# A fused decoder block: second norm's tiles 1 to 3 turned by SyncE's transposing transfers instead of TensorE

**Profiler page.** How to read it: one execution, slowest core, us unless ns; L and a number is a source line. 1 busy time by engine, 2 the same in 40 slices (tenths; PEclk the granted TensorE clock), 3 DMA queues, 4 the chain that set the end, 5 groups by cost and what they waited for, 6 DMA issues and landing times.

```text
span 995.8 us, 18586 instructions; the slowest of 8 cores (993.2 to 995.8 us)
## 1 busy us (share of the span) xinstructions
PE 939.4 (94%) x5152; PEld 414.4 (42%) x5152; DVE 690.3 (69%) x1049; ACT 557.6 (56%) x765; POOL 28.7 (3%) x56
## 2 busy tenths in 40 slices
PE   1479999999999999999999999999999999999998
PEld 1234444444444434343434344444444444444443
DVE  1157959767857898987778788967645666665557
ACT  4068899899898998888888841441231111111110
POOL 4000000000000000000000000000000000000000
PEclk9679999999999999999999999999999999999999
DMA  9997202200632163155555577054054051300013
GB/s 182 167 211 169 86 2 43 44 1 1 149 72 56 63 164 66 28 86 85 86 85 86 85 161 243 20 88 83 2 85 80 6 86 25 61 1 2 23 76 157
DMA packets 15647, 80.09 MB, mean 80 GB/s; under 512 B 1728, under 2 KB 1856, under 8 KB 9920
## 3 DMA queue, kind: packets, MB, share of 16 engines
q0 software_dynamic: 7488, 50.33, 29.6%
q1 hardware_dynamic: 8064, 28.56, 8.3%
HBM read 118.73 MB, written 8.39 MB: 128 GB/s over the span
## 4 chain that ended last, share of the span: by engine, by line
PE 89%; DMA 4%; issue 2%; DVE 2%; ACT 2%; POOL 0%; DVEq 0%; ACTq 0%; SPq 0%; POOLq 0%
PE ps L1076 22%; PE ps L1064 22%; PE ps L999 8%; PE ps L1093 6%; PE ps L969 5%; PE ps L1043 5%; PE ps L1087 5%; PE ps L1124 4%; PE ps L1107 4%; DMA arena<-w_ada 3%; PE ps L986 3%; PE ps L1128 1%; PE ps L953 1%; DMA arena<-x 1%; PE ps L976 1%
## 5 line engine op out<-in xcount | busy, mean ns | idle before, releaser
L1076 PE MATMUL ps<-arena 128*128 128x512 bf16 x1024 | 228.7, 379 | 2.0 <-DVE arena L1415 2.0
L1064 PE MATMUL ps<-arena 128*128 128x512 bf16 x1024 | 228.9, 379 | 0.3 <-issue 0.3
L1442 DVE TENSOR_TENSOR arena<-arena 128x1024 bf16<-128x1024 f32 (+3 forms) x160 | 169.5, 1060 | 46.5 <-ACT arena L1249 45.6
L1222 ACT ACTIVATE arena<-ps 128x512 f32<-128x512 f32 x96 | 57.3, 597 | 242.8 <-PE ps L1064 242.8
L1234 ACT ACTIVATE arena<-ps 128x1024 f32<-128x1024 f32 (+3 forms) x160 | 143.4, 896 | 35.8 <-PE ps L1128 23.4
L1415 DVE TENSOR_TENSOR arena<-arena 128x512 bf16<-128x512 f32 x128 | 88.6, 692 | 98.6 <-ACT arena L1222 94.9
L1242 ACT ACTIVATE arena<-arena 128x1024 bf16<-128x1024 f32 (+3 forms) x160 | 148.9, 931 | 9.8
L1249 ACT ACTIVATE arena<-ps 128x1024 f32<-128x1024 f32 (+3 forms) x160 | 142.3, 889 | 16.0 <-PE ps L1093 15.2
L1076 PEld LDWEIGHTS ps<-arena 128*128 128x128 bf16 x1024 | 98.3, 98 | 122.7 <-issue 7.6
L1064 PEld LDWEIGHTS ps<-arena 128*128 128x128 bf16 x1024 | 98.5, 98 | 117.2 <-issue 3.1
L1422 DVE TENSOR_TENSOR arena<-ps,arena 128x512 f32<-128x512 f32 x128 | 88.4, 691 | 36.4 <-PE ps L1076 34.7
(11 more groups left out here) (92 smaller groups left out, 640.4 us busy)
## 6 DMA issues: line engine op xcount, KB each, us to landing
arena<-w_ff POOLq DMA_DIRECT2D x28, 1024.0 KB, 15.5
arena<-w_ada POOLq DMA_DIRECT2D x12, 1024.0 KB, 10.5
arena<-x SPq DMA_DIRECT2D x16, 512.0 KB, 7.1
out<-arena SPq DMA_DIRECT2D x15, 512.0 KB, 2.6
arena<-x SPq DMA_DIRECT2D x3, 2048.0 KB, 19.2
arena<-w_in POOLq DMA_DIRECT2D x4, 1024.0 KB, 56.6
arena<-w_out SPq DMA_DIRECT2D x8, 512.0 KB, 4.4
arena<-w_in POOLq DMA_DIRECT2D x4, 512.0 KB, 29.8
```

Source lines behind the costliest of these rows:

```text
L1064: last = pe.matmul(bank(BANK[g]), lhsT=ring[base + h][:, kc % 4, ffc * 128:(ffc + 1) * 128], rhs=h2T[t][:, kc, :], start=kc == 0, stop=kc ...
L1076: last = pe.matmul(bank(BANK[g]), lhsT=gT[s % 2][:, ffc, tbi * 128:(tbi + 1) * 128], rhs=ring[base + 2 + h][:, ffc % 4, fh * 512:(fh + 1) ...
L1442: dve.tensor_tensor(out=a_v[n % NA][:, :, qlo:512], in0=u_v[n % 4][:, :, qlo:512], in1=r_v[n % 2][:, :, qlo:512], op=ALU.mult).then_inc(v_ ...
```

**Timings so far.**

| | before |
|---|---|
| median of three runs | 997.18 us |
| profiled execution, its own time | 997.44 us |
| its span, slowest core (core 5) | 995.8 us |
| spans of the eight cores | 993.2 to 995.8 us |
| TensorE busy | 939.4 us, 94% |
| VectorE busy | 690.3 us, 69% |
| ScalarE busy | 557.6 us, 56% |
| TensorE's part of the chain that ended last | 89% |
| granted TensorE clock, mean | 0.984 |

**Computes.**

```python
h = modulate(rms_norm(x, norm1_g), shift1, scale1)
b_gate, c_gate, u, q, k, v = jnp.split(h @ w_in, IN_SPLITS, axis=-1)
y_conv = b_gate * causal_depthwise_conv(c_gate * u, conv_w)
# q, k: RMS-normed per head; then, per block of 128 queries, with causal s < t:
z = jnp.einsum("bthd,bshd->bhts", qb, kb) * scale
a = exp(log_sigmoid(z) + (sum of log_sigmoid(z) - z over the later keys))
y_attn = jnp.einsum("bhts,bshd->bthd", a, vb)
mix = concat([rms_norm(y_conv, conv_out_g), rms_norm(y_attn, attn_out_g)])
x = x + gate1 * (mix @ w_out)
h2 = modulate(rms_norm(x, norm2_g), shift2, scale2)
x = x + gate2 * (jnp.square(jax.nn.relu(h2 @ w_ff1)) @ w_ff2)
```

**Patch.** TensorE no longer transposes the second norm's tiles 1, 2 and 3. SyncE issues twelve transfers with `transpose=True`, one for each 128 tokens, from the scaled rows into `h2T`; each waits for its NN. ScalarE and VectorE then apply scale and shift in place in `h2T` in SBUF, once all four transfers of the tile have landed. The rewriting of the shared row buffer waits for the transfer of its part. GpSimd's queue loads slots 4 to 7 only when all twelve transfers have landed. The planner gives such a transfer 1.5 us on the queue and 4.5 us to landing (8.0 while other loads run). Apart from that, the planner lets filler use all eight banks until V of tile 0 is done, not only Q; each matmul of Q's second half of tile 0 waits for its own column block; and four of the planner's constants (QFIRST, AGE_D, AGE_S, LOOK) have other values, so the three lists change in many places. The same code for the first norm is there, with an empty list of tiles (TURN1).

```diff
+TURN1 = ()
+TURN2 = (1, 2, 3)
...
-    norm2 = lambda t: [("N", t, kc) for kc in range(8)]
+    norm2 = lambda t: [("N", t, kc) for kc in range(8)] if t not in TURN2 else []
...
+        if k == "N" and t[1] in TURN2:
+            return 0.5
...
+    if k == "N" and t[1] in TURN2:
+        return 0.25
...
+FIRST8 = ("V", 0, 0, 1)
...
-QFIRST = 4
+QFIRST = 2
...
-AGE_A, AGE_D, AGE_S = 0, 1, 10
-LOOK = 30
+AGE_A, AGE_D, AGE_S = 0, 0.5, 16
+LOOK = 25
...
+    for t in TURN2:
+        for b in range(4):
+            move("S", ("turn2", t, b), 0.0, ("D", ("NN", t, b)), ("D", ("VA", NU - 1)))
...
-    move("G", ("w1", -1, 0), 4.0, *[("P", ("O", 3, 3, 1, 1))])
+    move("G", ("w1", -1, 0), 4.0, *[("P", ("O", 3, 3, 1, 1))], *[("M", ("turn2", t, b)) for t in TURN2 for b in range(4)])
...
-        if ("P", ("Q", 0, 7, 1)) not in fin:
+        if ("P", FIRST8) not in fin:
             return range(8)
...
+            if mb == 0.0:
+                now[e] = t + 1.5
+                done(("M", name), t + (8.0 if links > t else 4.5))
+                continue
...
+        for t in TURN2:
+            sp.wait_ge(p_o, NU)
+            for b in range(4):
+                sp.wait_ge(v_ev, VEV[("NN", t, b)])
+                sp.dma_start(out=h2T[t][:, :, b * 128:(b + 1) * 128], in_=xn2[t][:, b, :], transpose=True).then_inc(ld_turn2[t][b], 16)
...
         pool.wait_ge(p_fill, last_of(("O",), (3,)))
+        for t in TURN2:
+            for b in range(4):
+                pool.wait_ge(ld_turn2[t][b], 16)
         w1_load(0, 0, 4)
...
                 for kc in range(4 * h, 4 * h + 4):
+                    if t == 0 and h == 1:
+                        pe.wait_ge(v_ev, VEV[("TM", 0, kc)])
                     last = pe.matmul(bank(BANK[g]), lhsT=win[f][:, kc, it % 4 * 128:it % 4 * 128 + 128], rhs=hT[t % 2][:, kc, :], start=kc == 0, stop=kc == 7)
...
-                act.activation(out=h2T[t][:, kc, :], in_=bank_bf(BANK[task]), func=AF.Identity, scale=sm(SM_A2 + kc), bias=sm(SM_S2 + kc)).then_inc(a_ev, 1)
+                act.activation(out=h2T[t][:, kc, :], in_=h2T[t][:, kc, :] if t in TURN2 else bank_bf(BANK[task]), func=AF.Identity, scale=sm(SM_A2 + kc), bias=sm(SM_S2 + kc)).then_inc(a_ev, 1)
...
-                    dve.wait_ge(p_fill, FILL[("N", t - 1, 7)])
+                    if t - 1 in TURN2:
+                        dve.wait_ge(ld_turn2[t - 1][tbi], 16)
+                    else:
+                        dve.wait_ge(p_fill, FILL[("N", t - 1, 7)])
...
-                dve.tensor_scalar(out=h2T[t][:, kc, :], in0=bank_bf(BANK[task]), scalar1=sm(SM_A2 + kc), scalar2=sm(SM_S2 + kc), op0=ALU.mult, op1=ALU.add).then_inc(v_ev, 1)
+                dve.tensor_scalar(out=h2T[t][:, kc, :], in0=h2T[t][:, kc, :] if t in TURN2 else bank_bf(BANK[task]), scalar1=sm(SM_A2 + kc), scalar2=sm(SM_S2 + kc), op0=ALU.mult, op1=ALU.add).then_inc(v_ev, 1)
```

More of the change, by code:

```diff
@@ L79, in filler @@
     conv = lambda t: [("C", t, j, p, h) for j in range(4) for p in range(3) for h in range(2)]
-    norm = lambda t: [("T", t, kc) for kc in range(8)]
+    norm = lambda t: [("T", t, kc) for kc in range(8)] if t not in TURN1 else []
     qk = lambda t, m: [("Q", t, m, 0), ("Q", t, m, 1), ("Q", t, 4 + m, 0), ("Q", t, 4 + m, 1)]
@@ L255, in plan @@
                 op("D", ("TM", t, kc), ("A", x), ("D", ("A", 1)))
-        hT = lambda t, hs=(0, 1): [("D", ("TM", t, kc)) if t == 0 and kc > 3 else ("A" if on_act(("T", t, kc)) else "D", ("T", t, kc)) for h in hs for kc in range(4 * h, 4 * h + 4)]
+        hT = lambda t, hs=(0, 1): [("D", ("TM", t, kc)) if t == 0 and kc > 3 or t in TURN1 else ("A" if on_act(("T", t, kc)) else "D", ("T", t, kc)) for h in hs for kc in range(4 * h, 4 * h + 4)]
         if k == "Q":
@@ L328, in plan @@
                 op("D", x[:-1], ("P", x), ("D", ("A", 10)), ("D", ("A", 11)))
+    for t in TURN1:
+        for kc in range(8):
+            op("D", ("TM", t, kc), *[("M", ("turn1", t, b)) for b in range(4)])
+    for t in TURN2:
+        for kc in range(8):
+            op("A" if on_act(("N", t, kc)) else "D", ("N", t, kc), *[("M", ("turn2", t, b)) for b in range(4)])
     for t in range(4):
         for b in range(4):
-            op("D" if t else "A", ("X", t, b), ("M", ("x", t, b)), ("P", ("T", t - 1, 7)) if t else None)
+            op("D" if t else "A", ("X", t, b), ("M", ("x", t, b)), (("M", ("turn1", t - 1, b)) if t - 1 in TURN1 else ("P", ("T", t - 1, 7))) if t else None)
             op("D", ("XN", t, b), ("A", ("XR", t, b // 2)))
@@ L338, in plan @@
         for b in range(4):
-            op("D", ("NN", t, b), ("A", ("NR", t, b // 2)), ("P", ("N", t - 1, 7)) if t else None, ("M", ("out", 0)) if t else None)
+            op("D", ("NN", t, b), ("A", ("NR", t, b // 2)), (("M", ("turn2", t - 1, b)) if t - 1 in TURN2 else ("P", ("N", t - 1, 7))) if t else None, ("M", ("out", 0)) if t else None)
     op("D", ("AF",), *[("D", ("A", c)) for c in (6, 7, 8, 9)])
@@ L380, in plan @@
         move("S", ("x", 3, b), 0.5, ("D", ("XN", 2, b)))
-    move("S", ("g1b",), 0.5, ("P", ("T", 3, 7)))
-    move("S", ("wo", 0), 0.5, ("P", ("T", 3, 7)))
+    turned = lambda t: ("M", ("turn1", t, 3)) if t in TURN1 else ("P", ("T", t, 7))
+    for t in TURN1:
+        for b in range(4):
+            move("S", ("turn1", t, b), 0.0, ("D", ("XN", t, b)), *tile_ops(t - 2, Q))
+    move("S", ("g1b",), 0.5, turned(3))
+    move("S", ("wo", 0), 0.5, turned(3))
     move("S", ("wo", 1), 0.5, ("D", ("XN", 3, 2)))
@@ L760, in build @@
     ld_x1 = [sem("ld_x1_%d" % i) for i in range(4)]
+    ld_turn1 = {t: [sem("ld_turn1_%d_%d" % (t, b)) for b in range(4)] for t in TURN1}
+    ld_turn2 = {t: [sem("ld_turn2_%d_%d" % (t, b)) for b in range(4)] for t in TURN2}
     ld_ring = [sem("ld_ring%d" % i) for i in range(8)]
@@ L796, in _ @@
                 sp.dma_start(out=xs[t][b], in_=x_d[tb * 128:(tb + 1) * 128, :]).then_inc(ld_xs[t][b], 16)
-        sp.wait_ge(p_fill, FILL[("T", 3, 7)])
+        for t in TURN1:
+            sp.wait_ge(p_fill, last_of(("Q", "V", "C"), (t - 2,)))
+            for b in range(4):
+                sp.wait_ge(v_ev, VEV[("XN", t, b)])
+                sp.dma_start(out=hT[t % 2][:, :, b * 128:(b + 1) * 128], in_=xn[:, b, :], transpose=True).then_inc(ld_turn1[t][b], 16)
+        if 3 in TURN1:
+            for b in range(4):
+                sp.wait_ge(ld_turn1[3][b], 16)
+        else:
+            sp.wait_ge(p_fill, FILL[("T", 3, 7)])
         sp.dma_start(out=g1b, in_=bada_d[2 * D:3 * D].partition_broadcast(128)).then_inc(ld_g1b, 16)
@@ L934, in h_ready @@
             if t:
-                pe.wait_ge(v_ev, max(VEV[("T", t, kc)] for h in hs for kc in range(4 * h, 4 * h + 4)))
+                pe.wait_ge(v_ev, max(VEV[("TM" if t in TURN1 else "T", t, kc)] for h in hs for kc in range(4 * h, 4 * h + 4)))
             else:
@@ L964, in fill @@
                 else:
-                    h_ready(t, (1,))
-                    if t == 0:
+                    if t:
+                        h_ready(t, (1,))
+                    else:
                         pe.wait_ge(ld_winb[f], 16)
                 for kc in range(4 * h, 4 * h + 4):
+                    if t == 0 and h == 1:
+                        pe.wait_ge(v_ev, VEV[("TM", 0, kc)])
                     last = pe.matmul(bank(BANK[g]), lhsT=win[f][:, kc, it % 4 * 128:it % 4 * 128 + 128], rhs=hT[t % 2][:, kc, :], start=kc == 0, stop=kc == 7)
@@ L1211, in part @@
                 t, kc = task[1:]
-                act.wait_ge(p_fill, FILL[task])
                 act.wait_ge(v_ev, VEV[("AF",)])
-                if t == 3:
-                    act.wait_ge(v_a, NU)
-                act.activation(out=h2T[t][:, kc, :], in_=bank_bf(BANK[task]), func=AF.Identity, scale=sm(SM_A2 + kc), bias=sm(SM_S2 + kc)).then_inc(a_ev, 1)
+                if t in TURN2:
+                    for b in range(4):
+                        act.wait_ge(ld_turn2[t][b], 16)
+                else:
+                    act.wait_ge(p_fill, FILL[task])
+                    if t == 3:
+                        act.wait_ge(v_a, NU)
+                act.activation(out=h2T[t][:, kc, :], in_=h2T[t][:, kc, :] if t in TURN2 else bank_bf(BANK[task]), func=AF.Identity, scale=sm(SM_A2 + kc), bias=sm(SM_S2 + kc)).then_inc(a_ev, 1)
             if k == "F1":
@@ L1260, in part @@
                 t, b = task[1:]
-                dve.wait_ge(p_fill, FILL[("T", t - 1, 7)])
+                if t - 1 in TURN1:
+                    dve.wait_ge(ld_turn1[t - 1][b], 16)
+                else:
+                    dve.wait_ge(p_fill, FILL[("T", t - 1, 7)])
                 dve.wait_ge(ld_xs[t][b], 16)
@@ L1274, in part @@
             if k == "TM":
-                kc = task[2]
-                dve.wait_ge(a_ev, AEV[("T", 0, kc)])
-                dve.tensor_scalar(out=hT[0][:, kc, :], in0=hT[0][:, kc, :], scalar1=sm(SM_A1 + kc), scalar2=sm(SM_S1 + kc), op0=ALU.mult, op1=ALU.add).then_inc(v_ev, 1)
+                t, kc = task[1:]
+                if t:
```

(11 more changed lines are left out.)

**Predicted.** TensorE was taken to bound the kernel where the change acts. From 997.2 us, minus 7 for transpositions, minus 1.5 for values in all banks, plus 1 for a late start, came 989.7 us, range 984.5 to 996.5.

**After the run.** Run time went down by 1.2%.

The changed kernel takes 985.07 us (median of 4, 984.5 to 985.91) against 997.14 us: ratio 0.9881, 95% interval 0.9863 to 0.9898, or 12.1 us less. Times are medians over all executions of a kernel. One of six executions of the kernel with all but the turning took 1015.57 us, with one die at a lower granted clock; it counts in that kernel's median of 994.27 us (993.79 without it), but not in its ratio.

The account below looks back on a forecast made before the run.

Parts of the forecast that it names:

- TensorE bounds the place where the change acts: From step 3's second half (605.86 us) on, work leaving TensorE shortens the end one for one: about 7 us for 96 transpositions.
- A late start of step 4: Tile 1's transfers must land before step 4, with 8.79 us of w_out matmuls as cover; 1 us allowed for lateness.
- The way to the other side: Transfers of 5 us each, one after another, hold step 4 back some 12 us: about 1001 us; slower had chance 0.11.
- Tiles 2 and 3 have whole steps of 27.6 us as cover: In steps 4 to 6, the transfers of tiles 2 and 3 each have a 27.6 us step to land in.
- The later weight load has room too: The weight load that now starts later costs nothing, since steps 4 to 6 need none of it.
- Values in all banks, 1.5 us of the 3.9: Ahead of attention, values in eight banks fill TensorE's idle stretches of 1.85 and 2.04 us; 1.5 us counted as gain.
- The changed order counted as zero: The changed order of the engines' lists was counted as zero, with 2 us either way.

**Why the prediction was right, and where it was off.**

**The main cause of the measured outcome** is the work that left TensorE: with the turning alone the kernel took 989.5 us against 997.7, 8.2 of the 12.1 us. The rest comes from the values computed in all eight banks, together with the planner's new constants: that part alone took 994.3 us, 3.5 us less by its ratio.

**TensorE bounds the place where the change acts.** Right. From the start of step 3's second half to the end the time fell from 389.9 to 382.2 us, the same in the kernel with the turning alone. The prediction had about 7 us: 5.4 to 6.5 us of transpositions and most of 1.1 us of gaps. Measured: 6.1 us of busy time, and 1.5 us that TensorE had been idle between 640 and 720 us.

**A late start of step 4, 1 us added.** It did not come. The prediction had no duration for a transposing transfer; it is 1.3 us on the queue and 3.2 us to landing, both overlapped with the VectorE work that makes the rows. But the margin was small: tile 1's last block was scaled at 648.07 us, and the first matmul that reads it started 1.0 us later. The way to the other side, 5 us for each transfer in a row, did not happen in the change.

**"Tiles 2 and 3 have whole steps of 27.6 us as cover."** Right for the order before the change, and wrong for the one after it: with the transpositions gone, in the kernel with the turning alone too, the plan puts the first 16 matmuls of step 5 ahead of step 4's second half. So tile 2 had 13.8 us after the start of step 4 and was ready 1.8 us early.

**"The later weight load has room too."** True, and it missed what the wait is for. With the loads let go at the end of w_out, as before the change, the kernel took 1008.4 us: a transposing transfer that shares the engines with four 1 MB loads landed after 28 us instead of 3.2, TensorE waited 21.4 us ahead of step 5, and its clock fell to 0.50. Holding the loads back is worth 23 us; without that wait the change would be a loss of 10.8 us.

**Values in all banks, 1.5 us of the 3.9.** This is the term that was mis-sized: 4.1 us at the start of step 3's second half, 3.5 us in the time with this part alone. The prediction counted only idle time, and too little of it: ahead of attention the waits fell from 1.85 + 0.20 + 2.04 = 4.1 us to 0.83 + 0.94 = 1.8 us, which is 2.3 us. The clock gave as much again: in the kernel before TensorE was granted 0.76 between 60 and 74 us, with those waits in it, and 1.00 after; its 128 matmuls for values took 33.5 us and then 31.2 us, another 2.3 us. That the clock goes with the bank limit is shown: in this stretch it was 0.76 or 0.88 on all eight cores before the change and on all eight with the turning alone, and 1.00 on 31 of the 32 cores of the four kernels in which values may use eight banks. The two windows:

```profile
60.00:74.00 14.00, 9.91 (x37) 0.76 1.03 191
```

```profile
60.00:74.00 14.00, 11.65 (x56) 1.00 1.03 197
```

A second fall of the clock, for 3.4 us near 176 us, hit the profiled core before the change and not the one after. Eight matmuls for q and k of that stretch, before and after:

```profile
176.29 3.47 PE L969 MATMUL ps<-arena 128*128 128x512 bf16 x8
```

```profile
173.81 1.89 PE L1015 MATMUL ps<-arena 128*128 128x512 bf16 x8
```

That is 1.6 us. It came on seven of the eight cores before the change and on two of eight after, but with the turning alone, where TensorE's list is that of before up to there, on three of eight. So how much of it is the change's, and how much chance, is not shown. The three make 6.2 us against 4.1 measured. Of the difference 0.9 us is that the first matmuls for q and k started later in the profiled execution after the change (49.47 against 48.59 us); where the other 1.2 us went is not traced.

**The changed order counted as zero.** It is not zero, it is tied to the banks. With the bank limit as before, the four constants change no task of TensorE's or ScalarE's list; the constants alone were not run. With eight banks and the old constants the kernel took 1002.6 us, 5.0 us more than before the change; with the new ones (and Q's finer waits, which left that wait at 2.5 us against 2.4) 994.3 us. The eight banks alone would have been a loss.

The sum, 989.7 us, was 4.6 us above the measured 985.1, near the low end of the range (984.5). The errors that can be traced all lay on one side: some 2 us on the values (1.5 against 3.5), 1 us for a late start that did not come, and some 1.2 us on the turning (7 against 8.2 measured alone). The mechanism of the larger part was right; the sum stayed in the range by only 0.6 us.

**What to carry to other kernels.**

Work that leaves a bounding engine is worth its busy time and the small gaps around it; then ask when the replacement must be ready in the order that is really issued, not in steps. A transfer cut into small packets should not share the DMA engines with large ones when something waits for it: order them by a wait, even when the large one has time to spare. An idle stretch of TensorE can cost more than its length, since matmuls behind it ran at the lower clock here: 1.8 us behind a wait of 21.4 us, and 2.3 us beside 4.1 us of waits ahead of attention. And when a resource limit in a planned schedule is lifted, its priorities may have to be set anew: here the gain of 3.5 us was a loss of 5.0 us with the old ones.

**What the runs showed of the hardware.**

- A transposing transfer of 128 x 1024 bf16 within SBUF: 1.27 us on the queue, 3.2 us to landing with the engines free. The hardware queue had 20736 packets instead of 8064, so the twelve made 12672, 1056 each: 256 KB in packets of about 0.25 KB.
- The same transfer landed after 28 us when four loads of 1 MB were in flight; the two queues then sent packets one for one (166 to 164, 183 to 184), though those of one were thirty times as large, and SyncE's queue itself stood for up to 23.9 us at one issue.
- In that kernel TensorE's granted clock was 1.00 from 656 to 662 us, where its wait began, and 0.50 between 668 and 683 us of the wait; the first 16 matmuls behind it took 5.3 us instead of 3.5.
- Ahead of attention, with waits of 4.1 us in the stretch, the granted clock from 60 to 74 us was 0.76 or 0.88 on 16 of 16 cores; with waits of 1.8 us it was 1.00 on 31 of 32.
